# A late first decay load, g_b's first half behind the norm, and a shorter look-ahead in a hybrid pooling and retention block on eight cores

## Chip, cores and metric

One Trainium2 chip, eight cores, one program on all of them. The metric is the device time of the slowest core in microseconds: for the kernel before, the median of three runs is 319.19 us (319.07 to 319.93). The profile is of one further execution, on its slowest core unless a core is named. TensorE is called PE in the rows, VectorE DVE, ScalarE ACT, GpSimd POOL; SPq and POOLq are the queues from which SyncE and GpSimd issue loads.

## The reference

All in float32, on x of 1024 tokens by 1024 channels:

```python
h = rms_norm(x, norm_in)
a_in, a_gate, q, k, v, r_gate, g_a, g_b = split(h @ w_in)
ya = (pool_mixer(a_in, w_pool, pool_scale) * silu(a_gate)) @ w_a
o = retention(rotary(q), rotary(k), v)      # 4 heads, chunks of 64, decay matrices; each head RMS-normed
yb = (o * silu(r_gate)) @ w_b
merged = sigmoid(g_a) * ya + sigmoid(g_b) * yb
out = rms_norm(x + merged @ w_o, norm_out)
```

## The kernel before, in words

Each core owns 128 of the 1024 tokens and computes everything for them alone; keys, scores and the sums over all tokens are computed from the whole of x on each core. There is no communication between cores.

**Products.** A float32 operand is split into a high part (ScalarE, a copy that rounds, line 740) and a rest (VectorE, value minus high part, line 962, with a scale line 965). A product is three matmuls (`mm3`, lines 477 to 479): high by high, and the two cross terms.

**Weights.** They come as units of 128 x 1024 float32, 512 KB each. The SP queue loads a unit into one of five raw buffers (`w_raw`, line 443); ScalarE makes the high part and VectorE the rest, into a ring of five slots, and of ten once the scores are done (`ring`, `wide` and `far` are three places of the same ring). The load of a unit waits until VectorE has done the rest of the unit five loads before it (line 425). ScalarE waits for the load and for the slot.

**Order.** `STEPS` is the order of TensorE, written by hand. A step is a block of units (`block(name, i, first, last)`) or a single act. ScalarE, VectorE and GpSimd follow `WORK`, which `split_order` makes from it: ahead of each step stand the splits of all units up to those the step has used, plus the look-ahead of the last `("ahead", n)`. The queue of loads follows the same order. So an engine that waits for a unit's load does not get to the step behind it.

**The start.** The SP queue issues x in 12 pieces with pieces of the first key weights between them; ScalarE and VectorE split each piece (x_hi and x_lo), and TensorE computes the first keys (`first_keys`), whose last contraction tile needs the last piece of x. On GpSimd's queue `load_decay(0)` (line 912) loads the first head's decay matrix, 320 KB, at step `("own", 0)`. Its reader is the multiplication of the scores by decay in `take_scores` of VectorE (line 1110). Behind it GpSimd computes the reciprocal roots of x (`rstd`).

**The second half.** sum_x i is the product of scores and x for one channel tile (24 matmuls, one unit); ScalarE and VectorE split it into g_hi and g_lo; values i multiplies that by v's weights (12 matmuls, two units) into four banks, one per head. Around them stand r_gate and g_b, projections of the core's own tokens, four units to a half. After values 7 comes `o_norm`: ScalarE squares and sums each head (line 872), GpSimd adds epsilon and takes the power -0.5 (lines 939, 940), VectorE multiplies the head by that and by r_gate (line 1179). yb_turn i transposes a head on TensorE (line 638); ScalarE makes yb_hi, VectorE yb_lo. w_b has two halves of eight units; after each VectorE multiplies by g_b and adds the other branch (`merged`, lines 1192 and 1195). m_turn i transposes that, ScalarE makes m_hi, VectorE m_lo, and w_o has eight units, the last four of which need m_turn 1. Then come the residual, the last norm and the store.

Before the change the first half of g_b is computed in two pieces: units 0 and 1 after r_gate, ahead of sum_x 3, units 2 and 3 right after `o_norm`. The look-ahead is 8 from there until w_b 0, and 2 after it.

Of the kernel before, what the change touches and what calls it, by code (L numbers as in the profile page):

```python
# [92 lines left out]
def block(name, i, first=0, last=None):  # L93
    return (name, i, first, BLOCK_UNITS[name] if last is None else last)
# [5 lines left out]
X_PIECES = tuple((k, half * HALF, (half + 1) * HALF) for k in range(4) for half in range(2)) + \  # L100
# [29 lines left out]
    ("rope", 3, 1), block("r_gate", 0), ("ahead", 6), ("split_s", 0), ("scores", 6), ("take", 6), ("scores", 7),  # L130
    ("take", 7), ("late", 0), ("split_s", 1), ("split_s", 2), ("split_s", 3), ("late", 1), block("r_gate", 1),
    block("sum_x", 0), block("sum_x", 1), block("values", 0), block("values", 1), block("sum_x", 2),
    block("r_gate", 2), block("r_gate", 3), block("g_b", 0, 0, 2), block("sum_x", 3), block("values", 2),
    block("sum_x", 4), ("ahead", 4), ("ahead", 2), ("ahead", 8), block("values", 3), block("sum_x", 5),
    block("values", 4), block("sum_x", 6), block("values", 5), block("sum_x", 7), block("values", 6),
    block("values", 7), ("o_norm", 0), block("g_b", 0, 2, 4), ("yb_turn", 0), ("yb_turn", 1), block("g_b", 1),
    ("yb_turn", 2), ("yb_turn", 3), block("w_b", 0), ("ahead", 2), block("w_b", 1, 0, 6), ("m_turn", 0), block("w_b", 1, 6, 8), block("w_o", 0, 0, 2), ("m_turn", 1),
    block("w_o", 0, 2, 8),
]


# [82 lines left out]
def build(nc, wstream, x_turned, x_rows, x_cols, own_turned, decays, gains, norm_out, trig_keys, trig_queries, consts,  # L224
          out):
    with ExitStack() as ctx:
        def sem(name):
            return ctx.enter_context(nc.semaphore(name))
# [3 lines left out]
        def at(name, shape, dt, offset):  # L232
            return nc.alloc_sbuf_tensor_at(name, [P, *shape], dt, offset=offset)
# [59 lines left out]
        a_gate, g_b = at("a_gate", [D_MODEL], F32, gate_room), at("g_b", [D_MODEL], F32, gate_room)  # L293
# [5 lines left out]
        r_gate = at("r_gate", [HEADS * DV], F32, gate_room + 8 * K)  # L299
# [39 lines left out]
        x_hi_s, x_lo_s = sem("x_hi_ready"), sem("x_lo_ready")  # L339
# [553 lines left out]
        @block_.gpsimd  # L893
        def _(pool):
            count = [0]

            def link(ins):

                count[0] += 1
                ins.then_inc(pool_order, 1)  # L900
                pool.wait_ge(pool_order, count[0])

            nc.gpsimd.memset(ones[:], 1.0).then_inc(ones_s, 1)
            nc.gpsimd.memset(ms[:, BEFORE:BEFORE + 1], 1.0).then_inc(ms_set_s, 1)
            for t, value in ((eps_k, EPS), (minus_half, -0.5)):
                link(nc.gpsimd.memset(t[:], value))

            def load_decay(h):
                if h:

                    pool.wait_ge(s_f_s, 2 * h)
                nc.gpsimd.dma_start(decay[:], decays[h]).then_inc(decay_in, 16)

            def rstd(n, cols):
                pool.wait_ge(x_sq, n)
                link(nc.gpsimd.tensor_tensor(ms[:, cols], ms[:, cols], eps_k[:, cols], ALU.add))
                nc.gpsimd.tensor_tensor(rs[:, cols], ms[:, cols], minus_half[:, cols], ALU.pow).then_inc(x_rs_s, 1)

            for step in WORK:
                name, i = step[:2]  # L920
                if step == ("own", 0):
                    load_decay(0)
                elif step == ("stat", STATS[1]):
                    rstd(2, slice(OWN, OWN + 2))
                elif step == ("stat", STATS[-1]):
                    rstd(SLOTS + 2, slice(0, SLOTS))

                    pool.wait_ge(x_rs_s, 2)
                    nc.gpsimd.tensor_tensor(rs_sq[:], rs[:], rs[:], ALU.mult).then_inc(rs_sq_s, 1)

                    nc.gpsimd.tensor_tensor(o_eps[:], eps_k[:, 0:1], ms[:, OWN:OWN + 1], ALU.mult).then_inc(o_eps_s, 1)
                elif name == "take" and i % 2 == 1 and i < 2 * HEADS - 1:
                    load_decay(i // 2 + 1)

            pool.wait_ge(o_eps_s, 1)
            for h in range(HEADS):
                one = slice(h, h + 1)
                pool.wait_ge(o_sq, h + 1)
                link(nc.gpsimd.tensor_tensor(o_ms[:, one], o_ms[:, one], o_eps[:], ALU.add))
                nc.gpsimd.tensor_tensor(o_rs[:, one], o_ms[:, one], minus_half[:, one], ALU.pow).then_inc(o_rs_s, 1)  # L940

            pool.wait_ge(y_sq, 1)
            link(nc.gpsimd.tensor_tensor(y_ms[:, 0:1], y_ms[:, 0:1], eps_k[:, 0:1], ALU.add))
            pool.wait_ge(y_sq, 2)
            nc.gpsimd.tensor_tensor(y_ms[:, 1:2], y_ms[:, 1:2], y_ms[:, 0:1], ALU.add).then_inc(y_part_s, 1)
            pool.wait_ge(y_total_s, 1)
            nc.gpsimd.tensor_tensor(y_rs[:], y_ms[:, 2:3], minus_half[:, 0:1], ALU.pow).then_inc(y_rs_s, 1)
# [394 lines left out]
```

## Time and profile before

| | |
|---|---|
| median of three runs | 319.19 us |
| the profiled execution | 317.27 us |
| its span on the slowest core (7) | 315.4 us |
| spans of all cores | 310.8 to 315.4 us |
| TensorE busy | 298.6 us, 95% |
| VectorE busy | 241.2 us, 76% |
| ScalarE busy | 184.2 us, 58% |
| GpSimd busy | 11.2 us, 4% |
| loaded from HBM per core | 77.62 MB, 248 GB/s over the span |

The span runs from the first to the last instruction of a core; the execution's own time has 1.9 us around it. Busy shares are means over stages with different limits: what a stage is worth is read from the waits in it.

### The profile page before, as it was taken

How to read it: one execution, taken by the hardware profiler on the slowest of the kernel's cores; microseconds unless marked ns; L12 is line 12 of the kernel's file. 1: busy time of each engine (PE TensorE's matmuls, PEld its weight loads, DVE VectorE, ACT ScalarE, POOL GpSimd, SP SyncE). 2: the span in 40 equal slices, each digit the busy share in tenths (PEclk: the TensorE clock that was granted, in tenths of full speed). 3: DMA queues.
4: the chain of work that ended last, by engine and by line, in shares of the span. 5: the costliest groups of instructions: out<-in, count | busy, mean ns of one | idle time of the engine just before them, and what ended most of it. 6: DMA issues, size and time to landing. Idle time of an engine off the chain costs nothing.

```text
span 315.4 us, 4946 instructions; the slowest of 8 cores (310.8 to 315.4 us)
## 1 busy us (share of the span) xinstructions
PE 298.6 (95%) x1504; PEld 252.2 (80%) x1504; DVE 241.2 (76%) x299; ACT 184.2 (58%) x255; POOL 11.2 (4%) x29
## 2 busy tenths in 40 slices
PE   6889999999999999999999999999999976999992
PEld 5767788899989898888888888888888855888771
DVE  0668878588888568999696899687687396977793
ACT  3664646752625557355464689576667369655552
POOL 1000010000002000000000000000000004000001
PEclk9799999999999999999999999999999999999998
DMA  5999799876869886689819998999988879699541
GB/s 155 291 331 318 193 275 330 257 263 211 250 189 282 258 253 202 180 246 275 272 35 265 317 297 262 279 275 301 305 241 278 297 250 300 184 314 297 192 164 67
DMA packets 23289, 78.47 MB, mean 249 GB/s; under 512 B 2720, under 2 KB 3616, under 8 KB 23264
## 3 DMA queue, kind: packets, MB, share of 16 engines
q1 hardware_dynamic: 22656, 76.61, 79.3%
q0 software_dynamic: 320, 1.31, 1.3%
q8 instruction: 13, 0.21, 0.3%
q10 hardware_dynamic: 288, 0.24, 0.2%
q14 instruction: 12, 0.10, 0.2%
HBM read 77.62 MB, written 0.52 MB: 248 GB/s over the span
## 4 chain that ended last, share of the span: by engine, by line
PE 62%; DMA 19%; DVE 6%; issue 4%; ACT 4%; SPq 2%; POOL 0%; POOLq 0%; ACTq 0%; DVEq 0%
DMA w_raw<-in_wstream 16%; PE pair L477 9%; PE pair L479 9%; PE pair L478 9%; PE proj L477 8%; PE proj L478 8%; PE proj L479 8%; PE proj L558 4%; DMA x_raw<-in_x_turned 4%; PE turn L654 3%; DVE ring_lo L962 3%; SPq L448 1%; PE proj L559 1%; PE turn L638 1%; ACT ring_hi L740 1%
## 5 line engine op out<-in xcount | busy, mean ns | idle before, releaser
L740 ACT ACTIVATE ring_hi<-w_raw 128x1024 fp32r<-128x1024 f32 x81 | 84.8, 1059 | 59.1 <-DMA w_raw<-in_wstream 32.1
L962 DVE TENSOR_TENSOR ring_lo<-w_raw,ring_hi 128x1024 fp32r<-128x1024 f32 x81 | 96.1, 1222 | 22.0 <-ACT ring_hi L740 20.9
L477 PE MATMUL pair<-x_hl,wk_hi 128*128 128x512 f32 x128 | 51.3, 400 | 3.7 <-DVE x_hl L965 3.7
L478 PE MATMUL pair<-x_hl,wk_hi 128*128 128x512 f32 x128 | 50.6, 395 | 0.0
L479 PE MATMUL pair<-x_hl,wk_lo 128*128 128x512 f32 x128 | 50.4, 394 | 0.0
L477 PE MATMUL proj<-ring_hi,own_hl 128*128 128x512 f32 x82 | 32.7, 398 | 0.0
L478 PE MATMUL proj<-ring_lo,own_hl 128*128 128x512 f32 x82 | 32.4, 395 | 0.0
L479 PE MATMUL proj<-ring_hi,own_hl 128*128 128x512 f32 x82 | 32.2, 393 | 0.0
L477 PEld LDWEIGHTS pair<-x_hl,wk_hi 128*128 128x128 f32 x128 | 24.4, 190 | 9.7 <-issue 4.8
L479 PEld LDWEIGHTS pair<-x_hl,wk_lo 128*128 128x128 f32 x128 | 24.5, 191 | 5.3
L478 PEld LDWEIGHTS pair<-x_hl,wk_hi 128*128 128x128 f32 x128 | 24.5, 191 | 4.8
L962 DVE TENSOR_TENSOR far_lo<-w_raw,far_hi 128x1024 fp32r<-128x1024 f32 x19 | 22.8, 1222 | 6.5 <-ACT far_hi L740 6.4
L740 ACT ACTIVATE far_hi<-w_raw 128x1024 fp32r<-128x1024 f32 x19 | 19.9, 1061 | 8.0 <-DMA w_raw<-in_wstream 7.5
L740 ACT ACTIVATE wk_hi<-w_raw 128x1024 fp32r<-128x1024 f32 (+1 forms) x11 | 9.1, 824 | 18.1 <-PE pair L479 9.4
L962 DVE TENSOR_TENSOR wide_lo<-w_raw,wide_hi 128x1024 fp32r<-128x1024 f32 x14 | 17.0, 1222 | 3.2 <-ACT wide_hi L740 3.0
L962 DVE TENSOR_TENSOR wk_lo<-w_raw,wk_hi 128x1024 fp32r<-128x1024 f32 (+1 forms) x11 | 10.2, 931 | 10.7 <-ACT wk_hi L740 10.5
L479 PEld LDWEIGHTS proj<-ring_hi,own_hl 128*128 128x128 f32 x82 | 15.4, 188 | 3.6
L477 PEld LDWEIGHTS proj<-ring_hi,own_hl 128*128 128x128 f32 x82 | 15.4, 188 | 3.4
L478 PEld LDWEIGHTS proj<-ring_lo,own_hl 128*128 128x128 f32 x82 | 15.4, 188 | 3.2
L740 ACT ACTIVATE wide_hi<-w_raw 128x1024 fp32r<-128x1024 f32 x14 | 14.7, 1059 | 4.7 <-DMA w_raw<-in_wstream 4.3
L965 DVE SCALAR_TENSOR_TENSOR x_hl<-x_raw,gain,x_hl 128x512 fp32r<-128x512 f32 (+1 forms) x12 | 10.9, 928 | 7.7 <-ACT x_hl L740 7.6
L558 PE MATMUL proj<-own_hl,ring_hi 128*128 128x264 f32 (+3 forms) x64 | 16.6, 345 | 0.0
(197 smaller groups left out, 561.4 us busy)
## 6 DMA issues: line engine op xcount, KB each, us to landing
w_raw<-in_wstream SPq DMA_DIRECT2D x113, 512.0 KB, 5.9
w_raw<-in_x_rows SPq DMA_DIRECT2D x9, 512.0 KB, 5.7
w_raw<-in_x_cols SPq DMA_DIRECT2D x8, 512.0 KB, 6.5
x_raw<-in_x_turned SPq DMA_DIRECT2D x8, 256.0 KB, 7.9
x_raw<-in_x_turned SPq DMA_DIRECT2D x4, 512.0 KB, 12.0
decay<-in_decays POOLq DMA_DIRECT2D x4, 320.0 KB, 6.6
trig_k<-in_trig_k SPq DMA_DIRECT2D x2, 512.0 KB, 16.8
w_raw<-in_own_turned SPq DMA_DIRECT2D x2, 376.0 KB, 15.9
```

The source lines that it names most:

```text
L448: sp.dma_start(x_raw[:, k, first:last], x_turned[k][:, first:last]).then_inc(x_in[n], 16)
L477: nc.tensor.matmul(dst, a_hi, b_hi, start=first, stop=False)
L478: nc.tensor.matmul(dst, a_hi, b_lo, start=False, stop=False)
L479: return nc.tensor.matmul(dst, a_lo, b_hi, start=False, stop=last)
L558: nc.tensor.matmul(both, wh[:, cols], own_hl[:, :, k, 0:rows], start=k == 0, stop=False)
L559: mm = nc.tensor.matmul(bank[:, 0:rows], wl[:, cols], own_hi[:, k, 0:rows], start=False, stop=k == KT - 1)
L638: mm = nc.tensor.transpose(bank[:, c * P:(c + 1) * P], src(c), ident)
L654: mm = nc.tensor.matmul(bank[:, cols], keys[:, j, s * TOK:(s + 1) * TOK], q_t[:, 2 * h + j, queries], start=j == 0, stop=j == 1)
L740: return nc.scalar.activation(dst, src, ACT.Copy, scale=scale)
L962: return nc.vector.tensor_tensor(dst, src, hi.bitcast(F32), ALU.subtract)
L965: return nc.vector.scalar_tensor_tensor(out=dst, in0=src, scalar=scale, in1=hi.bitcast(F32), op0=ALU.mult, op1=ALU.subtract)
```

## The change

It does three things. Load 0 of decay waits on GpSimd until all twelve pieces of x are split (`x_lo_s`). The first half of g_b, all four units, stands behind `o_norm`; nothing of it is left ahead of sum_x 3. The look-ahead is 5 from w_b 0 on (8 before) and 3 from w_b 1 on (2 before). The whole diff:

```diff
@@ STEPS
-    block("r_gate", 2), block("r_gate", 3), block("g_b", 0, 0, 2), block("sum_x", 3), block("values", 2),
+    block("r_gate", 2), block("r_gate", 3), block("sum_x", 3), block("values", 2),
     block("sum_x", 4), ("ahead", 4), ("ahead", 2), ("ahead", 8), block("values", 3), block("sum_x", 5),
     block("values", 4), block("sum_x", 6), block("values", 5), block("sum_x", 7), block("values", 6),
-    block("values", 7), ("o_norm", 0), block("g_b", 0, 2, 4), ("yb_turn", 0), ("yb_turn", 1), block("g_b", 1),
-    ("yb_turn", 2), ("yb_turn", 3), block("w_b", 0), ("ahead", 2), block("w_b", 1, 0, 6), ("m_turn", 0), block("w_b", 1, 6, 8), block("w_o", 0, 0, 2), ("m_turn", 1),
-    block("w_o", 0, 2, 8),
+    block("values", 7), ("o_norm", 0), block("g_b", 0), ("yb_turn", 0), ("yb_turn", 1), block("g_b", 1),
+    ("yb_turn", 2), ("yb_turn", 3), ("ahead", 5), block("w_b", 0), ("ahead", 3), block("w_b", 1, 0, 6), ("m_turn", 0), block("w_b", 1, 6, 8), block("w_o", 0, 0, 2), ("m_turn", 1), block("w_o", 0, 2, 8),
@@ load_decay
                 if h:
 
                     pool.wait_ge(s_f_s, 2 * h)
+                else:
+
+                    pool.wait_ge(x_lo_s, len(X_PIECES))
                 nc.gpsimd.dma_start(decay[:], decays[h]).then_inc(decay_in, 16)
```

## Rows read from the trace of the kernel before

**Rows 1.** The page, busy tenths and GB/s in 40 slices of 7.9 us.

```profile
PE   6889999999999999999999999999999976999992
GB/s 155 291 331 318 193 275 330 257 263 211 250 189 282 258 253 202 180 246 275 272 35 265 317 297 262 279 275 301 305 241 278 297 250 300 184 314 297 192 164 67
```

**Rows 2.** The cores: span, mean granted clock.

```profile
core 5: 313.2 us, clock 0.996
core 7: 315.4 us, clock 0.990
```

**Rows 3.** TensorE's waits on core 7: total, times, longest, in us.

```profile
PE pair L477 <- DVE x_hl L965: 3.7, 2, 2.5
PE turn L638 <- DVE r_gate L1179: 2.5, 1, 2.5
PE pair L477 <- DVE g_lo L965: 1.7, 2, 1.0
...
PE pair L477 <- DVE ring_lo L962: 0.6, 2, 0.3
```

**Rows 4.** The same on core 0 (first row) and core 5 (second).

```profile
PE turn L638 <- DVE merged L1195: 1.3, 1, 1.3
...
PE turn L638 <- DVE r_gate L1179: 0.8, 1, 0.8
```

**Rows 5.** Start: queues in 0 to 8 us, s_f, a stretch's table, VectorE's timeline.

```profile
q1 hardware_dynamic: 646, 0.93, 46.2%
q0 software_dynamic: 73, 0.32, 12.3%
...
L1110 DVE TENSOR_TENSOR s_f<-s_f,decay x8: 353/490/626, 101.1 to 188.5; 128x448 f32<-128x448 f32 x4, 128x192 f32<-128x192 f32 x4
...
8.00:27.00 19.00, 17.09 (x67) 13.49 (x67) 12.92 (x16) 12.04 (x16) 0.00 (x0) 0.91 0.97 301
...
25.52 1.28 DVE L965 SCALAR_TENSOR_TENSOR x_hl<-x_raw,gain,x_hl 128x1024 fp32r<-128x1024 f32 x1 [0.40 <-ACT x_hl L740]
```

In the queue rows the numbers are packets, MB and the share of 16 engines; in the stretch's row, for PE, PEld, DVE, ACT and POOL, busy us and count, then granted clock, DMA share and GB/s; in the timeline rows, start and duration in us, with the idle time before and what ended it in brackets.

**Rows 6.** Timelines around the norm: TensorE, ScalarE, VectorE.

```profile
260.58 0.39 PE L477 MATMUL proj<-far_hi,own_hl 128*128 128x512 f32 x1
261.27 0.39 PE L477 MATMUL proj<-far_hi,own_hl 128*128 128x512 f32 x1
266.03 1.18 PE L638 MATMUL turn<-const,r_gate 128*128 128x128 f32 x6 [2.51 <-DVE r_gate L1179]
273.60 0.49 PE L477 MATMUL proj<-ring_hi,yb_hi 128*128 128x512 f32 x1
...
257.21 1.06 ACT L740 ACTIVATE ring_hi<-w_raw 128x1024 fp32r<-128x1024 f32 x1 [0.53 <-DMA w_raw<-in_wstream]
262.58 0.58 ACT L872 ACTIVATE o_junk<-pair 128x512 f32<-128x512 f32 x1
...
264.94 3.29 DVE L1179 SCALAR_TENSOR_TENSOR r_gate<-pair,o_rs,r_gate 128x512 f32<-128x512 f32 x4 [0.93 <-POOL o_rs L940]
270.42 1.28 DVE L962 TENSOR_TENSOR yb_lo<-turn,yb_hi 128x512 fp32r<-128x512 f32 x2
```

**Rows 7.** The last stretch: VectorE, TensorE, the SP queue, two stretches' tables.

```profile
290.23 1.22 DVE L962 TENSOR_TENSOR far_lo<-w_raw,far_hi 128x1024 fp32r<-128x1024 f32 x1 [1.08 <-ACT far_hi L740]
...
294.98 0.40 PE L477 MATMUL proj<-far_hi,yb_hi 128*128 128x512 f32 x1
307.57 0.28 PE L477 MATMUL pair<-far_hi,m_hi 128*128 128x256 f32 x1
...
262.81 1.60 SPq L443 DMA_DIRECT2D w_raw<-in_wstream  x2
269.44 1.46 SPq L443 DMA_DIRECT2D w_raw<-in_wstream  x2
...
276.30:291.40 15.10, 15.10 (x68) 12.52 (x67) 10.85 (x11) 8.44 (x9) 0.00 (x0) 1.00 0.99 302
292.00:300.00 8.00, 7.51 (x36) 5.65 (x35) 5.86 (x8) 4.38 (x5) 0.00 (x0) 1.00 0.54 196
```

## The prediction, made before the changed kernel was run

> **What bounds the kernel now.** I read the page's slices first, then the spans of the cores, then TensorE's waits, then the places of the longest waits in order of time. TensorE is busy in nine tenths or more of almost every slice, while the loads mostly run between 180 and 330 GB/s [rows 1]; so a microsecond is won only where TensorE stands still, and only as far as the slowest core wins it. That is core 7, and core 5 is 2.2 us shorter [rows 2]. On core 7 TensorE waits 3.7 us at the start for x, 2.5 before the first yb_turn (for the product with r_gate), 1.7 for g_lo, and 0.6 in two waits for ring_lo [rows 3], which lie in w_o. Core 5 has only 0.8 of the yb_turn wait, and core 0 waits 1.3 us for merged, which core 7 does not [rows 4]. The program is the same on every core and no core waits for another, so such differences come from loads that land at different times.
>
> **The start.** The first decay load, on GpSimd's queue (q0), moves 0.32 MB in the first 8 us; all loads of the SP queue (q1) together move 0.93 MB in them [rows 5]. From 8 to 27 us the DMA engines are 0.97 busy at 301 GB/s, and the last piece of x is split at 25.52 + 1.28 = 26.80 [rows 5]. The order of the first keys puts 30 matmuls behind that piece, 0.23 us each [rows 6], so the first keys end some 7 us behind it, whenever it comes. Without decay ahead of it, each later piece has 0.33 MB less before it: 0.33 MB / 301 GB/s = 1.1 us. Lower bound: nothing, if the first microseconds are limited by something else than bytes. Upper bound: those 1.1 us, which TensorE's 3.7 us of waits for x leave room for. I take 1.0, near the upper end, since the row of 8 to 27 us shows engines that are full and every byte ahead of x delays it. The moved load now leaves at about 26.9 us, when x_lo is complete. Its first reader is the s_f multiplication, at 101.1 us [rows 5]: over 70 us of cover, so its own cost is nothing, and would be a wait of VectorE at 101 us if the cover were gone. Behind the new wait on GpSimd stands the first rstd, whose squares are computed from loads that the SP queue issues only after x; it needs nothing before them. Between 27 and 33 us decay shares the engines with the loads of w_raw. These had been queued behind the same 0.33 MB until now: no net cost.
>
> The Trainium skill's page "DMA: Bandwidth & Descriptors" (section Queues, rings and completion order) says that a DMA engine serves its queue rows in turn, packet by packet. By that rule decay would take its whole share from x while it is in the air, and the term would be 1.1; the trace shows the bytes of both queues in the same 8 us, and not the turns.
>
> **The norm of the sums.** TensorE's order after values 7 is two units of g_b from 260.58 on (a unit is 6 matmuls; three take 0.69 us, so a unit takes 1.4 and two 2.8), then a wait of 2.51 us, then yb_turn at 266.03 [rows 6]. The chain behind the wait begins with ScalarE's first square at 262.58; GpSimd's two small steps follow, VectorE's first product at 264.94, and TensorE at 266.03: 3.45 us from the square. The squares could start when the first unit of values 7 is done, 1.4 us before 260.6. But ScalarE works in order, and between the split of g_b 1's last unit (257.21) and the squares it has the splits of w_b's units 0 and 1, both behind their loads: it reaches the squares 3.4 us late.
>
> The change moves two units of g_b from before sum_x 3 to behind o_norm. TensorE's total is the same and it reaches o_norm 2.8 us earlier. The look-ahead of 8 now ends with g_b 1's last unit, so w_b's units 0 and 1 are split behind the squares. From the rows: that last g_b unit is split from 257.21 to 258.3 whether or not TensorE is early, since it waits for its load; squares from 258.3; yb_turn possible at 258.3 + 3.45 = 261.7. TensorE ends values 7 at 260.6 - 2.8 - 1.0 = 256.8 and has four units, 5.6 us, to do until 262.4. The wait is covered with 0.7 us over: a gain of 2.5. Bounds: 2.5, and 1.5 if TensorE arrives 1.7 us earlier still because the waits for g_lo go (then it has won those). I leave the g_lo waits where they are: ScalarE was held there by one load, and the loads keep their order behind it.
>
> The part before sum_x 3 gets no new wait: TensorE comes 2.8 us earlier to each sum and each sum's unit stands two places, 2 x 1.74 us or so, earlier in the splits.
>
> What is late next: VectorE, which does w_b's units 0 and 1 before the products now, does them behind the products and so ahead of yb_lo, 2 x 1.2 us. The first yb_lo ends at 270.42 + 0.64 = 271.1 and TensorE needs it at 273.60 [rows 6]: a lead of 2.5, 0.1 with both splits ahead of it, 0.8 with the slack just counted. Cost nothing; bounds nothing and 1.5.
>
> **Look-ahead 5, then 3.** With 8 ahead, VectorE splits all of w_b 1 (the last unit at 290.23 [rows 7]) before it merges the first half. Now three of its units stand behind the merge, so m_turn 0 finds merged ready: core 0's 1.3 us goes; on core 7 I count nothing. With 3 ahead instead of 2, w_o's first unit is split before m_turn 0, and the 0.6 us of ring_lo waits go.
>
> **The price.** TensorE uses a unit (512 KB) in 1.4 us, while from 276.3 to 291.4 the DMA engines are 0.99 busy at 302 GB/s, 1.74 us a unit [rows 7]. w_b 1's last unit is ready at 290.23 + 1.22 = 291.45 and used at 294.98: a lead of 3.5. TensorE comes 1.0 + 2.5 = 3.5 earlier, but the loads do not: w_raw is full while VectorE is at the norm, and the SP queue stands still from 264.4 to 269.44 [rows 7]. After the change it moves again when w_b's unit 0 is split: 258.3, plus 2.4 from square to product, 3.3 for four products, 1.2 for the split, 265.2. The load that leaves then stands two places earlier in the order, 2 x 1.74 = 3.5 us of loads: by count 0.7 earlier, I take 0.8. The lead is then 3.5 - 3.5 + 0.8 = 0.8. From there TensorE needs eight more units in 307.57 - 294.98 - 0.6 = 12.0 us [rows 7], and eight loads at 1.74 take 13.9. So the cost is at most 13.9 - 12.0 - 0.8 = 1.1, and at least nothing, if the loads are by then several units ahead of the splits. From 292 to 300 the engines were only 0.54 busy [rows 7], which speaks for the low end: I take 0.5.
>
> The Trainium skill's "HBM Reference" (section Specifications) gives about 358 GB/s for each core of a pair. By that a unit takes an estimated 1.46 us and the cost would be nothing. The row shows 302 in a full stretch, and the row decides.
>
> **Sum.** 1.0 + 2.5 + 0.6 - 0.5 = 3.6 off core 7's 315.4: 311.8. Core 5 goes from 313.2 by 1.0 + 0.8 + 0.6 - 0.5 to 311.3, if it has the ring_lo waits too; core 7 stays the slowest. The profiled execution took 317.27 us around its span of 315.4; it becomes 313.7. The median of the runs, 319.19, lies 1.9 above that execution and becomes 315.6.
>
> **The rivals.**
>
> (B) More: no late landing before g_lo, and no price. For it: the g_lo waits are one core's. Against: core 5, at 311.8 - 0.5 - 0.5 = 310.8, then sets the time, 3.8 below the median: 314.6.
>
> (C) At the start the change does not do what it says; x lands no sooner. For it: q1 moved little in the first 8 us beside a small share of decay's. Against: the full engines after them. 315.6 + 1.0 = 316.6.
>
> (D) yb_lo takes the place of the norm. For it: a lead of 0.8 by count. Price 1.5: 317.1.
>
> (E) Loads at 2.05 us a unit in the last stretch eat the gain: by F's formula 3.6 of 4.1, time 318.7, no difference that can be told.
>
> (F) Slower: the loads of w_b 1 and w_o cannot follow TensorE, which comes to them 3.5 us earlier. The cost is 8p - 12.8 at p us a unit. It decides from p = 2.11 (248 GB/s), where it equals the 4.1 won before it; at 2.4 (218 GB/s) it is 6.4, and the kernel takes 2.3 more: 321.5. For it: slices of 184 and 192 GB/s [rows 1]. Against: the row of 292 to 300, with 196 GB/s in engines half idle, shows that such rates came from too few requests, not from slow loads.
>
> **How the numbers follow.** Forecast 0.48, B 0.14, C 0.16, D 0.07, E 0.08, F 0.07. A measurement of this kernel tells about 0.3%, 1.0 us, from no change. Faster: 0.48 + 0.14 + 0.16 + 0.07 = 0.85; same 0.08 (E); slower 0.07 (F). The range runs from 313.8, which is B less the 0.8 by which the runs shown differ, to 318.3, which takes in D and the unknown costs on top of it, 1.1 + 0.1; E and F, 0.15, are left out.
>
> **What would show it.** Right: x's last piece split near 25.8 us on core 7; no wait or under 0.5 us before the first yb_turn, with the squares ahead of w_b's unit 0 on ScalarE; merged ahead of the last three splits of w_b 1 on VectorE. Wrong: x split as late as before (C); a wait for yb_lo at w_b's first matmuls (D); over 1.5 us of waits for ring_lo, wide_lo or far_lo after 285 us (E, F); or waits for weights before 200 us, for which I see no cause.

## The result and the profile after

The changed kernel takes 317.10 us as the median of six runs, against 319.13 for the kernel before, also of six. One run of the changed kernel, at 351.53 us with four cores at a granted clock of 0.81 to 0.83, is left out of the ratio, which is 0.9931, 95% interval 0.9903 to 0.9959. That is 2.2 us less (1.3 to 3.1), where 3.6 had been forecast. The profiled execution took 316.65 us; its spans run from 308.9 to 314.0 us, and core 5 is now the slowest; core 7, which was, is now the fastest. (One line of the order is gone, so an engine's line numbers are one lower or, for VectorE, two higher.)

TensorE's waits on core 5 of the changed kernel, in the columns of [rows 3]:

```profile
PE pair L476 <- DVE x_hl L967: 2.6, 3, 1.9
PE pair L476 <- DVE m_lo L964: 1.7, 1, 1.7
...
PE proj L476 <- DVE yb_lo L964: 1.3, 1, 1.3
PE turn L476 <- DVE s_lo L964: 1.0, 1, 1.0
PE turn L637 <- DVE q_n L1038: 0.7, 1, 0.7
PE turn L637 <- DVE merged L1197: 0.3, 1, 0.3
```

The product with r_gate, 2.5 us in [rows 3], has gone from the list, and so has ring_lo. Three others have come behind the norm: yb_lo, merged, and m_lo. All three are VectorE's work, and TensorE is now there first. The same list on cores 0 and 4:

```profile
PE turn L637 <- DVE merged L1197: 1.9, 1, 1.9
...
PE proj L476 <- DVE yb_lo L964: 2.0, 1, 2.0
...
PE turn L637 <- DVE merged L1197: 1.0, 1, 1.0
```

Over the eight cores the lists of the kernel before have r_gate with 1.40 us on the mean, merged (at m_turn 0, on three cores) with 0.44, and ring_lo with 0.6. Those of the changed kernel have merged (now at m_turn 1, on every core) with 0.97, yb_lo, on four cores, with 0.55, and m_lo, on core 5 alone, with 0.21. The sum is 1.7 instead of 2.4.

The norm, on core 5, ScalarE and TensorE. It is to be read against [rows 6]:

```profile
256.67 1.06 ACT L739 ACTIVATE ring_hi<-w_raw 128x1024 fp32r<-128x1024 f32 x1 [0.64 <-DMA w_raw<-in_wstream]
257.64 0.58 ACT L871 ACTIVATE o_junk<-pair 128x512 f32<-128x512 f32 x1
...
259.92 1.07 ACT L739 ACTIVATE ring_hi<-w_raw 128x1024 fp32r<-128x1024 f32 x1
...
262.44 0.82 PE L637 MATMUL turn<-const,r_gate 128*128 128x128 f32 x6
```

The squares start at 257.64, right behind the split of g_b's last unit, and w_b's unit 0 comes after them. The first transpose is at 262.44 without a wait. The prediction had 262.4, but for core 7, where it is at 260.1 here (261.7 on the mean of the cores); that the two figures agree is chance.

VectorE behind it:

```profile
263.40 1.21 DVE L964 TENSOR_TENSOR ring_lo<-w_raw,ring_hi 128x1024 fp32r<-128x1024 f32 x1
...
271.74 1.23 DVE L964 TENSOR_TENSOR ring_lo<-w_raw,ring_hi 128x1024 fp32r<-128x1024 f32 x1 [0.26 <-ACT ring_hi L739]
274.72 1.23 DVE L964 TENSOR_TENSOR ring_lo<-w_raw,ring_hi 128x1024 fp32r<-128x1024 f32 x1 [1.76 <-ACT ring_hi L739]
275.87 1.28 DVE L964 TENSOR_TENSOR yb_lo<-turn,yb_hi 128x512 fp32r<-128x512 f32 x2
...
299.94 1.23 DVE L964 TENSOR_TENSOR ring_lo<-w_raw,ring_hi 128x1024 fp32r<-128x1024 f32 x1 [2.10 <-ACT ring_hi L739]
301.08 0.68 DVE L964 TENSOR_TENSOR m_lo<-turn,m_hi 128x512 fp32r<-128x512 f32 x1
```

This is how the new waits arise. VectorE stands idle 1.76 us for a unit of w_b, and the second pair of yb_lo, which needs no load, stands behind it. At 299.94 it stands 2.10 us for a unit of w_o, and m_lo stands behind that. ScalarE has the cause, in its timeline, and TensorE the consequence:

```profile
298.77 1.06 ACT L739 ACTIVATE ring_hi<-w_raw 128x1024 fp32r<-128x1024 f32 x1 [2.42 <-DMA w_raw<-in_wstream]
...
276.80 0.47 PE L476 MATMUL proj<-far_hi,yb_hi 128*128 128x512 f32 x1 [1.34 <-DVE yb_lo L964]
302.02 0.47 PE L476 MATMUL pair<-ring_hi,m_hi 128*128 128x512 f32 x1 [1.68 <-DVE m_lo L964]
```

The list of waits names yb_lo and m_lo. The engine that makes them had been kept by a load for another unit, one place ahead in its order.

The start. VectorE's last piece of x on core 5, the queues in the first 8 us and the stretch behind them, and GpSimd's loads of decay:

```profile
25.24 1.28 DVE L967 SCALAR_TENSOR_TENSOR x_hl<-x_raw,gain,x_hl 128x1024 fp32r<-128x1024 f32 x1 [0.86 <-ACT x_hl L739]
...
q1 hardware_dynamic: 759, 1.14, 57.4%
...
8.00:27.00 19.00, 17.60 (x68) 13.60 (x69) 13.50 (x17) 12.91 (x18) 0.00 (x0) 0.91 0.97 291
...
L914 POOL DMA_DIRECT2D decay<-in_decays x4: 536/576/714, 27.2 to 178.4; - x4
```

q1 moved 1.14 MB in 8 us here. Over the eight cores it moved 1.10 MB on the mean (0.84 to 1.21), and before the change both queues together moved 1.14 (0.99 to 1.25). Decay leaves at 27.2 us.

### The profile page after: what moved, and what is told of

The parts are those of the page before. It is cut to its first block, busy times and chain, and to the rows that moved or that the text cites. A ratio compares the mean times of both kernels' runs of the same rounds, so it can differ in the third digit from the quotient of the medians.

```text
span 314.0 us, 4946 instructions; the slowest of 8 cores (308.9 to 314.0 us)
## 1 busy us (share of the span) xinstructions
PE 298.7 (95%) x1504; PEld 252.5 (80%) x1504; DVE 242.1 (77%) x299; ACT 185.8 (59%) x255; POOL 10.7 (3%) x29
## 4 chain that ended last, share of the span: by engine, by line
PE 64%; DMA 16%; DVE 8%; ACT 4%; issue 4%; SPq 3%; POOL 0%; POOLq 0%; DVEq 0%; ACTq 0%
PE pair L476 9%; DMA w_raw<-in_wstream 9%; PE pair L478 9%; PE pair L477 9%; PE proj L476 6%; PE proj L477 6%; PE proj L478 6%; DMA x_raw<-in_x_turned 4%; PE proj L557 4%; PE turn L653 3%; PE turn L478 3%; PE turn L477 3%; PE turn L476 3%; DMA trig_q<-in_trig_q 2%; DVE ring_lo L964 2%
## 5 line engine op out<-in xcount | busy, mean ns | idle before, releaser
L476 PE MATMUL proj<-ring_hi,own_hl 128*128 128x512 f32 x80 | 31.9, 398 | 0.0
L477 PE MATMUL proj<-ring_lo,own_hl 128*128 128x512 f32 x80 | 31.6, 395 | 0.0
L478 PE MATMUL proj<-ring_hi,own_hl 128*128 128x512 f32 x80 | 31.4, 393 | 0.0
L478 PEld LDWEIGHTS proj<-ring_hi,own_hl 128*128 128x128 f32 x80 | 15.0, 188 | 3.5
L476 PEld LDWEIGHTS proj<-ring_hi,own_hl 128*128 128x128 f32 x80 | 15.1, 188 | 3.3
```

What stands on the lines that cost most here:

```text
L476: nc.tensor.matmul(dst, a_hi, b_hi, start=first, stop=False)
L477: nc.tensor.matmul(dst, a_hi, b_lo, start=False, stop=False)
L478: return nc.tensor.matmul(dst, a_lo, b_hi, start=False, stop=last)
```

## The experiments

Every further kernel was timed beside the kernel before on the same chip, but the experiments ran in three groups on three chips, so ratios of different groups are compared through their own kernel before. A second view was needed, because an execution's time is that of its slowest core and the cores differ by 5 us. So the times below are also given as the mean over the eight cores of one profiled execution each, worked out from the trace as the time of four events: the end of the split of x's last piece, the start of sum_x 0, the start of yb_turn 0, and the end of the last matmul. The last column is the time from yb_turn 0 to the end of the last matmul. The seven kernels with both moves of the order and whole loads lie between 42.9 and 43.9 us there, and two of them that differ only in when decay is loaded (2 ahead, with and without decay at 65 us) lie 0.5 apart. So half a microsecond in this column, between single kernels, says nothing.

| kernel | ratio to before (95%) | x split | sum_x 0 | yb_turn 0 | last matmul | norm to end |
|---|---|---|---|---|---|---|
| before | 1 | 26.5 | 191.5 | 263.3 | 306.8 | 43.5 |
| changed | 0.9931 (0.9903 to 0.9959) | 25.8 | 191.8 | 261.7 | 305.2 | 43.5 |
| decay late alone | 0.9972 (0.9934 to 1.001) | 26.0 | 191.8 | 262.8 | 306.4 | 43.6 |
| g_b behind the norm alone | 0.9994 (0.9963 to 1.0026) | 27.1 | 192.3 | 262.1 | 307.2 | 45.1 |
| look-ahead 5 and 3 alone | 0.9958 (0.9929 to 0.9988) | 27.1 | 192.6 | 264.2 | 306.7 | 42.5 |
| g_b and look-ahead, decay early | 0.9941 (0.9908 to 0.9975) | 27.3 | 192.5 | 262.4 | 306.0 | 43.6 |
| changed, 6 ahead at the norm | 0.9983 (0.9956 to 1.001) | 26.1 | 191.4 | 261.3 | 305.2 | 43.9 |
| changed, 2 ahead from m_turn 0 | 0.9926 (0.9894 to 0.9957) | 26.0 | 191.6 | 261.7 | 304.6 | 42.9 |
| changed, both of these | 0.9930 (0.9906 to 0.9954) | 26.1 | 191.9 | 261.8 | 305.2 | 43.4 |
| changed, decay at 65 us | 0.9930 (0.9904 to 0.9955) | 25.9 | 191.8 | 261.7 | 305.1 | 43.4 |
| changed, half loads in w_b, w_o | 0.9917 (0.9883 to 0.9951) | 26.3 | 192.0 | 262.2 | 304.3 | 42.1 |
| the same, both look-aheads | 0.9886 (0.9843 to 0.9928) | 26.1 | 192.3 | 262.4 | 304.4 | 42.1 |
| 2 ahead and decay at 65 us | 0.9925 (0.9899 to 0.9951) | 26.2 | 192.4 | 262.3 | 305.7 | 43.4 |

**The first decay load alone.** Only this, in the kernel before:

```diff
+                else:
+
+                    pool.wait_ge(x_lo_s, len(X_PIECES))
```

> The kernel before with only the first decay load behind the split of x. Theory N (the norm is the whole gain; what the start gives is taken back by later waits on loads before the norm): the last piece of x is split about 0.7 us earlier on the mean of the cores, but TensorE waits longer before q_turn 0 or sum_x 0, and the time is within 0.5 us of before. Theory P (the prediction's terms): 1.0 us less, 318.1, with the same waits behind the start as before.

The ratio, 0.9972, is 0.9 us less with an interval that reaches 1, and so it holds both theories. The table tells more, as nine of its kernels have the load behind x and four ahead of it: x is split at 26.0 against 27.0 us on the mean of these groups, sum_x 0 starts at 191.9 against 192.2. The piece of x comes the full 1.0 us earlier, and 0.3 of that is left at sum_x 0. The spread within a group is larger than the second difference (191.4 to 192.4), and the four kernels that ran on one chip (this one and the next three) have 0.7 of 1.2 us left, not 0.3 of 1.0. So the loss on the way is likely rather than shown. TensorE's waits on core 5 here:

```profile
PE turn L638 <- DVE merged L1198: 1.3, 1, 1.3
PE turn L638 <- DVE r_gate L1182: 1.1, 1, 1.1
PE turn L638 <- DVE q_n L1039: 0.7, 1, 0.7
```

**g_b behind the norm alone.**

```diff
-    block("r_gate", 3), block("g_b", 0, 0, 2), block("sum_x", 3)
+    block("r_gate", 3), block("sum_x", 3)
...
-    ("o_norm", 0), block("g_b", 0, 2, 4)
+    ("o_norm", 0), block("g_b", 0)
```

> The kernel before with only g_b's first half moved behind the norm, look-ahead 8 and then 2 as before. Theory N: no wait before the first yb_turn on any core, but merged's first half, behind all splits of w_b 1, is waited for at m_turn 0 by 1 to 2.5 us on most cores, since TensorE comes earlier and the loads do not; time 0 to 1 us below before. Theory P: 2.0 to 2.5 us less, 316.9.

The time is unchanged, which is theory N's lower end, and P's 2.0 to 2.5 us are excluded. N did not have all of the reason: merged waits 0.9 us on the mean, and beside it yb_lo, which N did not name, 1.0. The wait of the norm is gone on every core, and the way from sum_x 0 to yb_turn 0 is 69.9 us instead of 71.8. All of it is given back: 45.1 us from the norm to the end instead of 43.5. Core 2, the slowest of this kernel:

```profile
PE proj L477 <- DVE yb_lo L962: 1.7, 1, 1.7
PE turn L638 <- DVE merged L1195: 1.7, 1, 1.7
...
PE pair L477 <- DVE ring_lo L962: 0.6, 2, 0.3
```

Seven of the eight cores wait for yb_lo, and seven for merged, where three had waited.

**The look-ahead alone.**

```diff
-    ("yb_turn", 3), block("w_b", 0), ("ahead", 2), block("w_b", 1, 0, 6)
+    ("yb_turn", 3), ("ahead", 5), block("w_b", 0), ("ahead", 3), block("w_b", 1, 0, 6)
```

> The kernel before with only the look-ahead changed to 5 and 3. Theory N: no waits at m_turn 0 nor for ring_lo in w_o, but 0.3 to 1 us at m_turn 1, which was none before: the sum is the same, and so is the time within 0.5 us. Theory P: 0.6 us less, no new wait.

1.3 us less (0.4 to 2.3), against N's nothing and P's 0.6, which the interval holds; the stretch from the norm to the end is 1.0 us shorter. Theory N fell on this point, narrowly: its 0.5 us lies at the edge of the interval. The waits at m_turn 0 and for ring_lo are gone, and of the wait for merged at m_turn 1 only 0.5 us on the mean has come, as N had it; but they don't balance.

**Both moves of the order, decay as before.**

> Both moves of the order, decay as before: the changed kernel without its first part. Theory N: as the changed kernel, 317.1, within 0.5 us, since the start gives nothing in the end. Theory P: 1.0 us slower than the changed kernel. Under both: no wait before the first yb_turn, about 1 us at m_turn 1.

0.9941 against the changed kernel's 0.9931: decay's part is worth 0.3 us in this comparison, below what can be told, and P's 1.0 is not excluded either. Beside the look-ahead alone (0.9958), g_b's move on top of it is worth 0.5 us by the ratios and 0.7 by the last matmul, which can't be told from nothing. The 43.6 us from the norm to the end are those of the kernel before: with g_b moved, the look-ahead is worth 45.1 - 43.6 = 1.5 us there, and pays for what g_b's move costs there.

**Six ahead at the norm, two ahead from m_turn 0, and both.** The two edits of the changed kernel are

```diff
-    ("o_norm", 0), block("g_b", 0)
+    ("o_norm", 0), ("ahead", 6), block("g_b", 0)
...
-    ("m_turn", 0), block("w_b", 1, 6, 8)
+    ("m_turn", 0), ("ahead", 2), block("w_b", 1, 6, 8)
```

and the third kernel has both.

> The changed kernel with a look-ahead of 6 instead of 8 from the norm to w_b 0, so that on VectorE two units fewer stand ahead of each pair of yb_lo. Theory Q (the waits behind the norm are acts that stand behind splits whose loads are late): the wait for yb_lo in w_b 0, 0.5 us on the mean of the cores of the changed kernel, is gone, and m_turn 1 waits as before or up to 0.5 us more, since TensorE comes to it earlier: 0 to 0.5 us less in all. Theory L (the loads of the last stretch bound it, whatever stands in front): the wait goes over into waits for weights of w_b 1 or w_o, time unchanged.

> The changed kernel with a look-ahead of 2 from m_turn 0 on, so that merged's second half stands behind the split of w_o's unit 1 and not also behind unit 2. Theory Q: m_turn 1 waits 0.2 us or less instead of 1.0 on the mean of the cores, w_o's unit 2 is ready in time, time 0.7 us less (316.4). Theory L: the wait goes over into one for ring_lo at w_o's unit 2, time unchanged.

> Both edits of the order together. Theory Q: neither a wait for yb_lo nor one over 0.3 us for merged, 1.0 to 1.5 us less than the changed kernel, 315.8. Theory L: as the changed kernel, with 1 us or more of waits for weights in w_b 1 and w_o.

Theory Q is right about what waits for what. With six ahead no core waits for yb_lo. With two ahead from m_turn 0 no core waits for merged. Theory L is right about the time of the first and of both. The first edit gave nothing; its ratio of 0.9983 even stands above the changed kernel's, with intervals that overlap, and its stage means do not bear a loss out. But the wait did not go to weights, as L had it: merged at m_turn 1 waits 1.4 us on the mean instead of 1.0, and m_lo 0.4 instead of 0.2. The second edit does not decide: it gives 0.6 us from the norm to the end, near Q's 0.7, and 0.2 in the timed ratio, whose interval holds both theories; 0.35 us of ring_lo have come in w_o, on every core. Both together give no more than one, 0.9930 where Q's 1.0 to 1.5 us ask for 0.990 or less. The waits for weights in w_b 1 and w_o are 1.2 us on the mean of the cores there. Core 4, the slowest with both edits, has them where L puts them:

```profile
PE pair L476 <- DVE ring_lo L964: 1.2, 1, 1.2
...
PE proj L476 <- DVE far_lo L964: 0.9, 1, 0.9
...
PE proj L476 <- DVE wide_lo L964: 0.7, 1, 0.7
```

**The first decay load at 65 us.** In the changed kernel the load is moved behind GpSimd's first rstd, and waits for `q_n_s` at 2 instead of `x_lo_s`:

```diff
-                if step == ("own", 0):
-                    load_decay(0)
-                elif step == ("stat", STATS[1]):
+                if step == ("stat", STATS[1]):
                     rstd(2, slice(OWN, OWN + 2))
+                    load_decay(0)
```

> The changed kernel with the first decay load only behind the second half of q (some 65 us instead of 27), after GpSimd's first rstd. Theory R (the wait at q_turn 0, 0.6 us on the mean of the cores with decay late and 0.2 without, comes from decay's own load at 27 to 35 us, which delays the loads of q): the wait falls to 0.2 and the time by 0.4 us. Theory S (it comes from TensorE being earlier, while q's loads follow only as w_raw comes free): the wait stays at 0.5 to 0.6 and the time too.

The wait at q_turn 0 fell to 0.1 us on the mean, as R had it, and the time stayed, as S had it. Among the other kernels with decay at 27 us that wait is anything from 0.1 to 0.6, and with decay at 65 and two ahead it is 0.4. So the wait varies with the execution more than with decay, and this experiment does not tell R from S.

**Half the bytes in the last stretch.** The changed kernel, and the one with both look-aheads, in which each load of w_b and w_o brings 64 of its 128 partitions. Their results are not the reference's; they are here for their times alone.

```diff
+                elif kind[0] == "unit" and kind[1] >= UNITS["w_b", 0, 0]:
+                    sp.dma_start(w_raw[0:P // 2, r, :], src[0:P // 2]).then_inc(raw_in[r], 16)
```

> The changed kernel in which each load of w_b and w_o brings only the first 64 of 128 partitions; the others hold what was there, so w_b's and w_o's products are computed with the wrong weights, in the same instructions. Theory L (loads bound the stretch behind the norm): the waits for yb_lo and for merged at m_turn 1, 1.5 us on the mean of the cores, go, and the time falls by 1.0 to 2.0 us below the changed kernel. Theory V (VectorE's own work there bounds it, 28 splits, the norm and the merges): both waits stay, time the same.

> The same with the look-ahead of 6 behind the norm and 2 from m_turn 0 on; w_b's and w_o's weights are incomplete as above. Theory L: the waits for weights (0.5 in w_b 1 and 0.8 in w_o on the mean of the cores) go as well, time as the half-load kernel without these two edits, within 0.5 us. Theory V: waits and time as with full loads.

From the norm to the end both take 42.1 us, 1.4 less than the changed kernel and 0.8 less than the lowest of the kernels with both moves and whole loads, with every instruction of VectorE and TensorE in place. The waits on the mean of the cores in the first: none for yb_lo in w_b, 0.3 instead of 1.0 for merged at m_turn 1, and 0.2 for yb_lo at yb_turn 2, which had 0.1. The second keeps 0.3 for ring_lo, which the loads thus don't make. That is theory L; V is out for all but these 0.3 to 0.5 us. The timed ratios (0.9917 and 0.9886 against 0.9931) point the same way, but neither alone can be told from the changed kernel's. The kernel before was not run with half the loads, so how much its own last stretch owes to them is not known. The stretch behind the norm on the slowest core, changed kernel first, half loads second, in the columns of [rows 7]:

```profile
262.00:300.00 38.00, 36.33 (x171) 29.46 (x169) 30.76 (x32) 23.73 (x27) 0.37 (x1) 1.00 0.91 277
```

```profile
262.00:300.00 38.00, 37.74 (x179) 31.02 (x178) 32.39 (x34) 25.36 (x30) 1.95 (x5) 1.00 0.58 144
```

TensorE is busy 37.7 of 38 us with half the bytes and 36.3 without, and the DMA engines 0.58 instead of 0.91.

**Two ahead and decay at 65 us.**

> The changed kernel with the look-ahead of 2 from m_turn 0 on and the first decay load behind q. If loads bound the last stretch, no order of the splits gives more than about 0.3 us: 0.992 of before, as either edit alone. If the two edits act on different waits and each wait counts in full, 0.4 and 0.8 us less: 0.989 of before.

0.9925: the first case. No version tried with whole loads is clearly faster than the changed kernel.

## Why the prediction was right or wrong

The sign and the range were right. The size was 1.4 us too large, and so lay outside the interval of the measured gain. The single cores were forecast wrongly: core 7 at 311.8 and slowest, core 5 at 311.3; in the profiled execution core 7 has 308.9 and core 5 314.0. Term by term:

- **The start, 1.0.** Right where it was worked out: x's last piece comes 1.0 us earlier over 13 kernels, the 0.33 MB at the rate of the full stretch. By sum_x 0 some 0.3 of it is left. The step carried the gain from the first keys to the end without another look at the waits between, q_turn 0 and s_lo of sum_x 0, which have 0.2 and 0.4 us on the mean of the cores before and 0.6 and 0.7 after. What takes it back stays open. Loads are one candidate; the granted clock, which the prediction left out, is another. Over the 104 cores of the 13 kernels the 23 that were granted the full clock up to the last piece of x had waited for x 1.4 us at the longest before 12 us (mean), and start sum_x 0 at 191.2. The 29 that were granted the lower level, 1.2 GHz, for longest there had first waited 3.8 us, and start it at 192.7, though their x was split only 0.8 us later. So the granted clock differs between cores as well, where the prediction put their differences down to loads alone. Which share of the later start is the clock's was not measured. The Trainium skill's "DMA: Bandwidth & Descriptors" (Queues, rings and completion order) says that a DMA engine takes turns between the rows it has work for, packet by packet. The 1.0 us agrees with decay having taken its share from x; no run shows the turns.
- **The norm, 2.5.** The mechanism was right: the squares stand ahead of w_b's unit 0 on ScalarE (at 257.64 on core 5), and TensorE reaches the transposes without a wait. The size was read on core 7, which had the largest wait of the eight; on the mean it was 1.4, and the table has 1.5 (71.5 to 70.0 us from sum_x 0 to yb_turn 0, means over the kernels without and with the move). Of that, 0.2 are the waits for g_lo, which the prediction left in place and which are gone on every core of the changed kernel. With 2.5 the step took the slowest core of one execution for the kernel. A wait that comes from late loads is on another core next time.
- **What is late next, nothing for yb_lo.** This is the step whose mechanism failed; by size the norm and the start are further off. The lead of 0.8 was counted for the first pair of yb_lo, which has 1.1 to 2.2 and is not waited for in w_b; the wait came at the second pair, which stands behind four more splits, and those behind loads. It costs 0.5 us on the mean in the changed kernel, and 1.0 with g_b moved alone. With half the loads it is gone, so the loads make it. It is rival D's mechanism, at a third of its price, beside the forecast and not in its place.
- **The look-ahead, 0.6.** Alone it measured 1.3, with 0.6 inside its interval (0.4 to 2.3), and 1.0 by the stretch. The merged term was set to nothing because core 7 had none; it was 0.44 on the mean. And not seen at all: with three ahead, merged's second half stands behind one more load, and m_turn 1 waits 1.0 us. With two ahead this wait is gone, and with half the loads 0.3 of it is left: it takes both, a split in front of merged and a late load for it.
- **The price, 0.5.** It was meant for waits for weights in w_o. By the half loads all that loads cost behind the norm is 1.4 us, above the upper bound of 1.1. That holds the waits for yb_lo and merged of the two points above, and is not to be added to them; nor is it all of the change's making. It does not look as expected: no core of the changed kernel waits over 0.2 us for weights there, but for acts that stand behind a split whose load is late. The lead of w_b 1's last unit, 3.5 us or more on every core before, is 1.3 to 2.2 us, where 0.8 was counted, with TensorE already held up by the waits in front. The queue moved again at 264.68 on core 5, where 265.2 was counted for core 7. The Trainium skill's "HBM Reference" (Specifications (TRN2)) has about 358 GB/s a core; the stretch ran at 277 with the engines 0.91 busy, and the measurement decides. By the page's figure the prediction's estimate was no price, and loads did cost time.

Together, by stages: 0.3 at the start, 1.5 at the norm, nothing from the norm to the end (43.5 us before and after), 1.8 in all, inside the measured 1.3 to 3.1. Behind the norm the look-ahead wins 1.5 us, and g_b's move costs 1.6 (45.1 less 43.5 us). The half loads show that loads cost the changed kernel 1.4 us there; that g_b's move costs its 1.6 because TensorE comes earlier to them is argued from this and the waits. Rival F's mechanism is that one; it decides at 4.1 us, and at most 1.4 were paid.

## What to carry to other kernels

A wait that names an act without a load may still be a load's: look one place ahead of the act in the order of the engine that makes it. Where every core runs the same program and they differ by waits for loads, a term read on the slowest core is too large; take the mean over the cores for a wait's worth. And when an engine is brought forward into a stretch whose transfers are already full, count the whole stretch's lead in bytes first: g_b's move won 1.5 us at the norm and alone was worth nothing at the end.

## What the runs showed of the hardware

Three things were not expected. In the first 8 us a core moved 1.14 MB on the mean with decay on the second queue and 1.10 without it: x and the weights took nearly all of decay's place, and x's last piece came 1.0 us earlier. On TensorE, a long first wait for x goes with a lower granted clock behind it: on core 7 before the change TensorE waited 2.53 us until 8.77 and was granted 0.91 on the mean from 8 to 27 us; on core 3 its longest wait there was 1.20 us and it was granted 1.00. And halving the bytes of 24 loads, with the engines' share down from 0.91 to 0.58, shortened the stretch by only 1.4 of 43.5 us: a share of 0.9 to 1.0 on the DMA engines was nearly, but not quite, hidden.
